# Column halves for the first compression products of a hybrid decoder step

## The diff under test

Each product with 128 stationary columns is replaced by two products with 64 stationary columns and the same moving tile. The first writes partitions 0 to 63 of the bank, the second partitions 64 to 127. The order of the pieces, the accumulation and the semaphores stay.

```diff
+COLUMN_HALVES = (slice(0, HD), slice(HD, P))
...
             for i in range(4 * part, 4 * part + 4):
                 rhs = self.RAW[s % 2][:, :, kind, i * 32:(i + 1) * 32].rearrange("p n (g c) -> p g n c", g=NKV)
-                last = pe.matmul(at, self.W1[:, kind, half, i, :], rhs, start=(half + i == 0), stop=(half + i == 8),
-                                 skip_group_check=True)
+                for cols in COLUMN_HALVES:
+                    last = pe.matmul(at[cols], self.W1[:, kind, half, i, cols], rhs, start=(half + i == 0),
+                                     stop=(half + i == 8), skip_group_check=True)
...
                 for i in range(lo, hi):
                     rhs = RAW[n][:, :, kind, i * 32:(i + 1) * 32].rearrange("p n (g c) -> p g n c", g=NKV)
-                    last = pe.matmul(at, W1[:, kind, half, i, :], rhs, start=(half + i == 0), stop=(half + i == 8),
-                                     skip_group_check=True)
+                    for cols in COLUMN_HALVES:
+                        last = pe.matmul(at[cols], W1[:, kind, half, i, cols], rhs, start=(half + i == 0),
+                                         stop=(half + i == 8), skip_group_check=True)
```

## The computation

```python
def compress(raw, pe, w1, b1, w2):
    ...
    blocks = blocks + pe[None, None, :, None, :]
    flat = blocks.transpose(0, 1, 3, 2, 4).reshape(B, nc, N_KV_HEADS, CMP_BLOCK * HEAD_DIM)
    out = jax.nn.gelu(flat @ w1 + b1) @ w2
    return out.transpose(0, 2, 1, 3)
```

## The kernel as it stood

| what | value |
|---|---|
| median of 3 runs | 959.05 us |
| the runs | 960.15, 959.05, 949.67 us |
| profiled execution | own time 949.67 us, span 949.6 us |
| TensorE matmul (PE) busy | 892.1 us, 94% of the span, 5366 instructions |
| TensorE weight load (PEld) busy | 463.9 us, 49%, 5367 instructions |
| VectorE (DVE) busy | 345.9 us, 36% |
| ScalarE (ACT) busy | 275.5 us, 29% |
| mean granted TensorE clock | 0.990 of full |
| HBM traffic | 310 GB/s over the span |

### Profiler output for the unedited kernel

One profiled execution on the slowest core, in us unless ns is written; L12 is line 12 of the kernel. 1 busy time (PEld: TensorE's weight loads), 2 busy tenths in 40 slices (PEclk: granted clock), 3 DMA queues, 4 the chain that ended last, 5 costly groups with the idle time before them and its releaser, 6 DMA issues. The chain is left out here.

```text
span 949.6 us, 14367 instructions
## 1 busy us (share of the span) xinstructions
PE 892.1 (94%) x5366; PEld 463.9 (49%) x5367; DVE 345.9 (36%) x1030; ACT 275.5 (29%) x611; POOL 31.9 (3%) x112
## 2 busy tenths in 40 slices
PE   4999999999999999989999996799979999999997
PEld 4877333343333444459766664455453333433332
DVE  2344022212222505345355555777254122312223
ACT  2132211121111211251476764566143111111111
POOL 0000000000000000023011110000000000000000
PEclk9999999999999999999999999899999999999999
DMA  9997999999999814465867745580076999999992
GB/s 307 382 372 287 379 420 421 420 419 419 419 419 424 331 38 204 170 238 163 303 240 244 257 164 194 203 335 2 1 276 227 390 420 420 420 419 420 418 418 90
DMA packets 66920, 287.07 MB, mean 302 GB/s; under 512 B 10448, under 2 KB 18000, under 8 KB 41239
## 3 DMA queue, kind: packets, MB, share of 16 engines
q1 hardware_dynamic: 64623, 279.41, 74.7%
q10 hardware_dynamic: 2224, 6.69, 1.8%
HBM read 279.06 MB, written 15.50 MB: 310 GB/s over the span
## 5 line engine op out<-in xcount | busy, mean ns | idle before, releaser
L989 PE MATMUL bank<-arena 128*64 128x512 f32 x1024 | 235.0, 600 | 0.0
L989 PEld LDWEIGHTS bank<-arena 128*64 128x64 f32 x1024 | 68.4, 137 | 135.3 <-issue 132.7
L1029 PE MATMUL bank<-arena,moe_hiddenT 128*64 128x512 f32 x512 | 113.4, 595 | 0.5
L1206 DVE TENSOR_TENSOR residual<-bank,residual 128x512 f32<-128x512 f32 (+1 forms) x96 | 61.3, 682 | 57.5 <-PE bank L1055 57.5
L1183 DVE TENSOR_TENSOR moe_hidden<-moe_silu,bank 128x256 f32<-128x256 f32 x32 | 13.5, 422 | 184.1 <-ACT moe_silu L1119 184.1
L1119 ACT ACTIVATE moe_silu<-bank 128x256 f32<-128x256 f32 x32 | 12.3, 383 | 215.5 <-PE bank L989 215.5
L1029 PEld LDWEIGHTS bank<-arena,moe_hiddenT 128*64 128x64 f32 x512 | 35.4, 137 | 66.5 <-issue 63.9
L302 PE MATMUL bank<-arena 128*128 128x256 f32 x192 | 45.2, 394 | 14.2 <-DMA arena<-in_pages_raw 12.5
L1197 DVE SCALAR_TENSOR_TENSOR moe_down_parts<-bank,moe_slot_weight,moe_down_parts 128x512 fp32r<-128x512 f32 x32 | 24.0, 751 | 94.6 <-ACT moe_down_parts L1141 94.6
L1055 PE MATMUL bank<-moe_down_parts,moe_scatter 128*128 128x512 f32 (+1 forms) x192 | 57.4, 421 | 0.2
L1141 ACT ACTIVATE moe_down_parts<-bank,moe_slot_weight 128x512 fp32r<-128x512 f32 x32 | 22.0, 687 | 95.8 <-PE bank L1029 95.8
(11 more groups left out here) (331 smaller groups left out, 1050.1 us busy)
## 6 DMA issues: line engine op xcount, KB each, us to landing
arena<-in_gate_up_units SPq DMA_DIRECT2D x128, 1024.0 KB, 18.2
arena<-in_down_units SPq DMA_DIRECT2D x64, 1024.0 KB, 19.4
arena<-in_pages_raw SPq DMA_DIRECT2D x32, 256.0 KB, 4.4
arena<-in_pages_sel SPq DMA_DIRECT2D x32, 256.0 KB, 5.4
upper_b<-in_pages_sel SPq DMA_DIRECT2D x32, 256.0 KB, 5.6
out_new_win_sample<-in_state_win SPq DMA_DIRECT2D x1, 8064.0 KB
arena<-in_kv_columns SPq DMA_DIRECT2D x3, 2048.0 KB, 25.2
upper_b<-in_pages_raw SPq DMA_DIRECT2D x24, 256.0 KB, 4.1
```

Of the source, the lines that this page charges most:

```text
L989: last = pe.matmul(ps[e % 2][g * CAP:(g + 1) * CAP, :], XS[:, k, x * CAP:(x + 1) * CAP], w[:, :, g, :], start=(k == 0), stop=(k == KD - 1))
L1029: last = pe.matmul(ps[3 + half][x * CAP:(x + 1) * CAP, :], HT[:, x, c, m * CAP:(m + 1) * CAP], RW[:, place_of(layer, n + x), c, half * 512 ...
L1206: V.tensor_tensor(hv, scatter_bank(p, m)[0:rows, :], hv, ALU.add).then_inc(added, 1)
```

## A guess before measuring

The prediction took TensorE to bound the kernel where the change acts. About 2 us more for pairs, less 1 or 2 us back at breaks, summed to about zero: 958 us, range 948 to 967 us.

## Measured

New time over old: 1.0083, so slower.

Over 20 runs each the changed kernel took 959.91 us (median) and the kernel before 954.68 us; the ratio of the undisturbed runs is 1.0083, 95% interval [1.0057, 1.0109]. That is 0.0083 x 954.68 = 7.9 us slower, between 5.4 and 10.4 us. The medians alone lie 5.2 us apart, the lowest runs 8.0 us (957.01 against 949.01). The forecast was a sum of about zero. The profiled execution after has a span of 967.7 us.

What follows compares the result with a forecast made beforehand.

Steps and rivals of the forecast that it cites:

- nearly every nanosecond by which a product grows or shrinks: Attention stage: products have no idle time before them, so a change in their length goes almost wholly into the end time.
- A pair costs what a product did: Unbroken stretches: a pair of 64-column products takes 220 or 221 ns against 217 ns, about 2 us more in all.
- the feared 111 us: Halves reading one strided tile might not overlap: 111 us more, end near 1070 us; slower by over 1% had chance 0.13.
- The breaks between pieces give 1 to 2 us back: After breaks, two smaller weight loads may start a piece earlier, returning 1 or 2 us of the 12 us held there.
- The scatter was wide, as assumed: Whole kernel: earlier runs at 950 and at 959 to 960 us set most of the forecast range.

## Afterwards

### Why the forecast failed: the products were right, the code's length was left out

**The main cause.** The forecast counted what the changed products cost where they stand, and came to about zero. The kernel is 7.9 us slower (959.91 against 954.68 us, ratio 1.0083 [1.0057, 1.0109]), mostly at a place that the change doesn't touch: the end of the first FFN. TensorE jumps there over some 350 instructions that run only when an expert overflows. Code comes in packets of 16 KB, 256 instructions. The change puts 384 instructions, 1.5 packets, ahead of the jump, so that its target lies in a packet not yet fetched. TensorE stood still for 3.55 and 3.86 us there in two traces, and 0.60 us in both of the kernel before. The granted clock fell to 1.2 GHz in that standstill and stayed there for 10.2 us in one trace and 3.4 us in the other, while the next stage began. The stretch from the FFN's last burst to the first projection grew from 9.40 us to 15.14 and 14.02 us: 4.6 to 5.7 us of the 7.9 us, some 3 us as standstill and 1.4 to 2.8 us as slower matmuls. The branch instruction itself lasts 3.33 and 3.64 us in these traces, with a packet of code starting 1.0 us after the branch does; it lasts 0.38 us in both of the kernel before.

That the median after lies only 2 us from the 958 us of the forecast is luck: 958 stood for no change against three early runs with a median of 959.05 us, and over 20 runs the kernel before is at 954.68 us.

That the place of the jump does it was shown both ways. Instructions that do no work, 97 of them added to the changed kernel, brought the standstill back to 0.70 us and the stretch to 9.50 us (955.81 us, ratio 1.0001 [0.9966, 1.0035]). Added to the kernel before, 129 of them brought 3.70 us and 15.31 us without a single pair (961.58 us, 1.0072 [1.0038, 1.0105]). With 241 added it was 0.62 us again. Pairs in the attention stage alone, behind the jump, left it at 0.60 us; pairs ahead of it alone made it 4.10 us.

The Trainium skill says in "Runtime: NRT & Kernel Launch", section "Instruction fetch mechanics", that code is refilled in blocks of 256 instructions, that a taken branch whose target isn't in the current window of two pages must first fetch the target's page, and that crossing a boundary in sequence is mostly hidden. The traces agree: in both of the changed kernel, with 50 packets each, the only idle time of TensorE over 1 us with the releaser "issue" is the one at this jump.

**The step that failed** is the first one: that nearly every nanosecond by which a product grows or shrinks, and by implication nothing else, goes into the end time. The list of what the change adds had products and weight loads in it, but not 1,024 instructions and where they push the code behind them. No term of the sum stood for that.

**A pair costs what a product did: right.** The forecast was 220 ns a pair, from rows in which column halves already alternate, against 217 ns. Measured in an unbroken stretch: 216 ns, before and after. The halves overlap though both read the same strided tile, so the feared 111 us did not come. With the order changed so that neighbours write the same half, the kernel took 992.54 us.

**The breaks between pieces give 1 to 2 us back: wrong in sign.** They cost. The attention stage's compression products span 131.9 us instead of 130.1 us, in two traces without half clock in that stage: one of the kernel before, and one of the changed kernel with added instructions that moved its jump to a cheap place. A piece that follows a 128-column matmul starts 202 to 205 ns after it instead of 108 to 113 ns, and a 128-column matmul that follows a piece 310 ns instead of 216 ns. Lighter weight loads did not help there, since the change between 128 and 64 columns adds 94 ns each time. Only next to matmuls that have 64 columns themselves did the pieces gain, in seven places, some 145 ns each. The Trainium skill states in "TensorEngine Tiling (Array Packing)", section "Key Properties", that changing the tiling mode drains TensorE. The 94 ns agree with that. In the pooling stage the same products span 72.4 us before and 72.4 to 72.8 us in the two traces with pairs and without half clock. The sum, forecast: +2 us for the pairs, -1 to -2 us at the breaks, nothing at the jump. Measured: 0, +1.9 to +2.3 us, and 4.6 to 5.7 us; together 6.5 to 8.0 us, beside 7.9 [5.4, 10.4] us from the timed runs.

**The scatter was wide, as assumed, and most of it is not from the jump.** The two first profiled spans are 949.6 and 967.7 us. Some 9 of those 18 us come from another wait of TensorE, with a half clock that comes and goes: near 430 us it waits up to 3.05 us for compression weights, and the clock lies at 1.2 GHz for 13.7 to 17.1 us from about there on, so that the next 64 matmuls take 13.9 us instead of 7.4 us. A second run of the unchanged kernel shows it as well (2.2 us, 13.7 us). Each trace in which this wait was 0.4 us or less had no half clock there, each with 2 us or more had it, and of two with 1.3 us one had it. What makes the transfer of those weights late was not tried. Nor is it settled whether the change makes it more frequent: both traces of the changed kernel have it, one of two of the kernel before. Another 2 us of the 18 come with 3.4 us of half clock at 72 us, in the pooling stage, which the second trace of the unchanged kernel has as well. For these reasons ratios of 12 runs are good to about 0.4% only (a copy of the kernel before gave 1.0038 [1.0007, 1.0070], pairs ahead of the jump alone 1.0022 [0.9988, 1.0056] with the standstill in its trace), and the account above rests on traces.

### What to carry to other kernels

Count the instructions that a change adds, not only their busy time: on an engine that jumps over unused code, half a packet of shift turned a jump of 0.60 us into a standstill of 3.5 to 4.1 us with half clock behind it. Look for idle time with the releaser "issue" behind a jump and compare it with the packets on the instruction queue; instructions that do no work move the jump back. They are not free everywhere: 129 of them ahead of the first product took 0.11 us each, outlasted a wait of 12 us and delayed that product by 3.5 us, while 241 spread between the products ahead of the jump left the kernel at 950.0 us in the one run made of it. Splitting a product into column halves pays nothing where the full width already streams at the same pace, and each change between widths has its price (94 ns here).

### What the runs showed of the hardware that I had not expected

- A jump over some 350 instructions cost 0.60 to 0.70 us or 3.55 to 4.10 us, by its place modulo 256 instructions, in 11 traces of the first FFN's end. In a twelfth, where it seems to land close to the end of a packet, 2.75 us more came five matmuls later.
- A standstill of under 4 us was followed by 3.4 to 10.2 us at 1.2 GHz, though TensorE had been busy for the 220 us ahead of it.
- TensorE overlaps matmuls on the two column halves to some extent even when the program gives four to eight products of one half first: 38 us slower (0.040 x 958.37, some 6 us of it at the jump), not 111. At the start of a long piece only the last three or four of a half's sixteen matmuls had one of the other half beside them.
